# A bias table repeated in two parts, value weights loaded over dead halves of the gate's operands, the gate's norm spread over more tiles

## What was changed

The table's DMA is split: rows 0 to 5 (heads 0 and 1) are repeated after the second halo piece instead of all 24 after the third, and rows 6 to 23 by a second DMA once the third unit of head 0 has its exponentials; the loads for head 2 wait for it. Value weights 0 and 2 are loaded as soon as the first halves of the gate's operands, whose memory they take, have been read; weight 1 and one halo block move up behind them, so the order on GpSimd's queue becomes 0, 2, 1, halo block 3, weight 3. The gate's layer norm of eight tiles is done at value tiles 1, 3, 6, 8, 11, 13, 15 and 18 instead of at every odd one of the first sixteen, and its second part on VectorE one tile later than its first.

```diff
--- before.py
+++ after.py
@@ -38,6 +38,9 @@
 
 OWN_T = list(range(16, 24))
 HALO_T = list(range(15, -1, -1))
+
+
+NORM_AT = {1: 0, 3: 1, 6: 2, 8: 3, 11: 4, 13: 5, 15: 6, 18: 7}
 V_ORDER = [(p, t) for p in range(4) for t in OWN_T] + [(p, t) for p in range(4) for t in HALO_T]
 V_SEQ = {pt: n for n, pt in enumerate(V_ORDER)}
 
@@ -709,10 +712,15 @@
                 for p in range(4):
                     for j, t in enumerate(OWN_T):
                         v_evac(p, t)
-                        if p < 2 and j % 2 == 1:
-                            c = 4 * p + j // 2
+                        if 8 * p + j in NORM_AT:
+                            c = NORM_AT[8 * p + j]
                             e.wait_ge(sg_var, c + 1)
                             e.sqrt(out=mv_b[:, c, 2:3], in_=mv_b[:, c, 2:3]).then_inc(sg_std, 1)
+
+                def repeat_table(r, n):
+
+                    e.dma_start(out=bass.AP(d_tz, r * TZROW, [[TZROW, n], [385, 128], [1, 384]]),
+                                in_=bass.AP(d_g, r * GROW, [[GROW, n], [0, 128], [1, 384]])).then_inc(tz_out, 16)
 
                 def qm_evacs(heads):
                     for h in heads:
@@ -725,16 +733,14 @@
                 for p in range(2):
                     for t in HALO_T:
                         v_evac(p, t)
+                e.wait_ge(g_out, 16)
+                repeat_table(0, 6)
                 for h in (1, 3):
                     name = ("km", h)
                     wait_full(e, name)
                     e.copy(out=KmT[:, h, :], in_=bank(name)[:, 0:256]).then_inc(free[PS[name][0]], 1)
                 for t in HALO_T:
                     v_evac(2, t)
-
-                e.wait_ge(g_out, 16)
-                e.dma_start(out=bass.AP(d_tz, 0, [[TZROW, 24], [385, 128], [1, 384]]),
-                            in_=bass.AP(d_g, 0, [[GROW, 24], [0, 128], [1, 384]])).then_inc(tz_out, 16)
                 for pi in range(2):
                     name = ("vm", pi, 1)
                     wait_full(e, name)
@@ -817,6 +823,8 @@
                     qk_evac(name)
                 for n, u in enumerate(SEQ):
                     exps(*u)
+                    if n == 2:
+                        repeat_table(6, 18)
                     for s in range(2):
                         if u[0] < 7:
                             for g in slots_of(n)[s][1]:
@@ -909,17 +917,9 @@
                                         op=ALU.mult).then_inc(consts, 1)
                     for j, t in enumerate(OWN_T):
                         v_evac(p, t)
-                        if p < 2 and j % 2 == 1:
-                            c = 4 * p + j // 2
+                        if 8 * p + j - 1 in NORM_AT:
+                            c = NORM_AT[8 * p + j - 1]
                             mv = mv_b[:, c, :]
-                            e.wait_ge(vg_ready, c + 1)
-                            e.bn_stats(out=stats_b[:, c, :], in_=vg[:, c, :]).then_inc(dve_step, 1)
-                            steps += 1
-                            e.wait_ge(dve_step, steps)
-                            e.bn_aggr(out=mv[:, 0:2], in_=stats_b[:, c, :]).then_inc(dve_step, 1)
-                            steps += 1
-                            e.wait_ge(dve_step, steps)
-                            e.tensor_scalar_add(out=mv[:, 2:3], in0=mv[:, 1:2], scalar1=LN_EPS).then_inc(sg_var, 1)
                             e.wait_ge(sg_std, c + 1)
                             e.reciprocal(out=mv[:, 2:3], in_=mv[:, 2:3]).then_inc(dve_step, 1)
                             steps += 1
@@ -932,6 +932,17 @@
                             e.wait_ge(dve_step, steps)
                             e.scalar_tensor_tensor(out=vln[:, c, :], in0=vg[:, c, :], scalar=mv[:, 2:3], in1=sgb[:, :],
                                                    op0=ALU.mult, op1=ALU.add).then_inc(vln_ready, 1)
+                        if 8 * p + j in NORM_AT:
+                            c = NORM_AT[8 * p + j]
+                            mv = mv_b[:, c, :]
+                            e.wait_ge(vg_ready, c + 1)
+                            e.bn_stats(out=stats_b[:, c, :], in_=vg[:, c, :]).then_inc(dve_step, 1)
+                            steps += 1
+                            e.wait_ge(dve_step, steps)
+                            e.bn_aggr(out=mv[:, 0:2], in_=stats_b[:, c, :]).then_inc(dve_step, 1)
+                            steps += 1
+                            e.wait_ge(dve_step, steps)
+                            e.tensor_scalar_add(out=mv[:, 2:3], in0=mv[:, 1:2], scalar1=LN_EPS).then_inc(sg_var, 1)
                         if p >= 2 and j % 2 == 1:
                             i = 2 * (j // 2) + (p - 2)
                             m = 4 * (p - 2) + j // 2
@@ -1202,8 +1213,12 @@
                         ks = slice(KG[s][0], KG[s][-1] + 1)
                         for pi in range(2):
                             cast(wsg[:, ks, pi * 256:(pi + 1) * 256], piece(d_winsg, pi)[:, ks, :]).then_inc(vg_in[s], 16)
+
+                wait_full(e, ("u", 0, 3, 1))
+                cast(ring[0][:, :, :], piece(d_winv, 0)).then_inc(ring_in[0], 16)
+                wait_full(e, ("vg", 0, 7))
+                cast(ring[2][:, :, :], piece(d_winv, 2)).then_inc(ring_in[2], 16)
                 wait_full(e, ("u", 1, 3, 1))
-                cast(ring[0][:, :, :], piece(d_winv, 0)).then_inc(ring_in[0], 16)
                 cast(ring[1][:, :, :], piece(d_winv, 1)).then_inc(ring_in[1], 16)
 
                 def load_xTh(tb):
@@ -1211,11 +1226,10 @@
                     for i in range(2):
                         cast(xTh[:, tb, 8 * i:8 * i + 8, :], v[:, 8 * i:8 * i + 8, :]).then_inc(xth_in[tb], 16)
 
-
+                load_xTh(3)
                 wait_full(e, ("vg", 1, 7))
-                cast(ring[2][:, :, :], piece(d_winv, 2)).then_inc(ring_in[2], 16)
                 cast(ring[3][:, :, :], piece(d_winv, 3)).then_inc(ring_in[3], 16)
-                for tb in (3, 2, 1):
+                for tb in (2, 1):
                     load_xTh(tb)
                 wait_free(e, ("rel", 2))
                 e.wait_ge(g_out, 16)
@@ -1349,6 +1363,8 @@
                         e.dma_start(out=xc0[:, :, :],
                                     in_=d_xo.ap().rearrange("(t p) c -> p t c", p=128)[:, :, 0:512]).then_inc(xc0_in, 16)
                     wait_full(e, ("pv", h, "r1", 3))
+                    if h == 1:
+                        e.wait_ge(tz_out, 32)
                     load_V1(h + 1)
                     wait_full(e, ("pv", h, "r4", 3))
                     load_V4(h + 1)
```

## The program it belongs to

```python
hcat = x @ w_in[l]
q_d, k_d, v_d, u_sg, v_sg, q_m = jnp.split(hcat, cuts, axis=-1)
# 8 heads, three patterns (window, dilation) = (128,1),(512,4),(2048,16)
bias = rel_bias[t5_bucket(jnp.maximum(steps, 0) * dilation)].transpose(2, 0, 1)
scores = einsum(q, k) * dh ** -0.5 + bias          # masked, softmax, times v
# gate: u * (tril(w_s) @ layer_norm(v) + b), v = gelu(v_sg), u = gelu(u_sg), chunks of 128
# 4 heads of cross-attention into 256 memory tokens
mix = concatenate([o_dil, o_sg, o_mem]) @ w_out[l]
x = layer_norm(DEEPNORM_ALPHA * x + mix, ln1_g[l], ln1_b[l])
f = (silu(x @ w_gate[l]) * (x @ w_up[l])) @ w_down[l]
x = layer_norm(DEEPNORM_ALPHA * x + f, ln2_g[l], ln2_b[l])
```

## Where the time went without the edit

| what | value |
|---|---|
| median of 3 runs (lowest to highest) | 1788.38 us (1656.27 to 1833.46) |
| profiled execution: time, span of its slowest core | 1661.08 us, 1659.5 us |
| spans of the eight cores | 1646.7 to 1659.5 us |
| TensorE busy | 1615.1 us, 97% of the span |
| VectorE, ScalarE, GpSimd busy | 508.2, 274.5, 102.1 us |
| DMA queue q10 (ScalarE's, the repeated table) | 3084 packets, 4.72 MB, 1.9% of 16 engines' span |
| `vd<-vst` stores | 96 of 64.0 KB, 15.4 us to landing (median) |

### Profiler output for the unedited kernel

The page is one execution under the profiler, slowest core; times in us unless marked ns, Lnnn a source line. Parts: engine busy times, 40 slices in busy tenths (PEclk is TensorE's granted clock), DMA queues, the critical chain, the costliest instruction groups (busy, mean ns, idle before and its releaser), DMA issues.

```text
span 1659.5 us, 26323 instructions; the slowest of 8 cores (1646.7 to 1659.5 us)
## 1 busy us (share of the span) xinstructions
PE 1615.1 (97%) x10646; PEld 989.6 (60%) x10646; DVE 508.2 (31%) x853; ACT 274.5 (17%) x474; POOL 102.1 (6%) x148
## 2 busy tenths in 40 slices
PE   7999996999999999999999999999999999999997
PEld 2588875455555555444444444444444478888886
DVE  0362100046556657981111111111111111111177
ACT  1310110144444342341000000000000000000000
POOL 4100000000000000000010010000000000000100
PEclk9999997999999999999999999999999999999999
DMA  9999878226767294446457485444444364486443
GB/s 143 144 173 171 157 131 108 57 49 123 139 128 138 75 305 123 157 140 127 77 88 134 76 125 98 76 77 76 77 76 77 51 202 72 71 118 93 89 152 129
DMA packets 157454, 191.82 MB, mean 116 GB/s; under 512 B 55023, under 2 KB 103919, under 8 KB 155800
## 3 DMA queue, kind: packets, MB, share of 16 engines
q0 software_dynamic: 67456, 125.58, 45.2%
q1 hardware_dynamic: 86796, 59.85, 12.7%
q10 hardware_dynamic: 3084, 4.72, 1.9%
HBM read 281.30 MB, written 39.10 MB: 193 GB/s over the span
## 4 chain that ended last, share of the span: by engine, by line
PE 91%; DVE 4%; issue 2%; DMA 2%; ACT 0%; POOL 0%; DVEq 0%; another core or an unknown queue 0%; ACTq 0%; POOLq 0%
PE psf L386 49%; PE psf L672 19%; PE psf L456 13%; PE psf L470 2%; PE psf L599 1%; DMA xTo<-xTo 1%; DMA ring<-winv 1%; PE psf L374 1%; DVE xr L1101 1%; PE psf L359 1%; DVE xr L1117 1%; PE psf L521 1%; PE psf L520 1%; DVE xr L1121 0%; PE psf L575 0%
## 5 line engine op out<-in xcount | busy, mean ns | idle before, releaser
L386 PE MATMUL psf<-x1T,gu 128*128 128x512 bf16 x2816 | 608.3, 379 | 1.8 <-ACT x1T L842 1.8
L386 PEld LDWEIGHTS psf<-x1T,gu 128*128 128x128 bf16 x2816 | 275.4, 98 | 333.5 <-issue 2.0
L1144 DVE TENSOR_TENSOR hTa<-psf,sgt 128x512 bf16<-128x512 f32 x58 | 40.1, 692 | 360.5 <-PE psf L386 360.5
L860 ACT ACTIVATE sgt<-psf 128x512 f32<-128x512 f32 x82 | 49.0, 597 | 517.4 <-PE psf L386 517.4
L386 PE MATMUL psf<-ring,xTh 128*128 128x256 bf16 x1024 | 115.2, 276 | 16.5 <-issue 14.6
L456 PE MATMUL psf<-xTh,ring 128*128 128x512 bf16 x512 | 126.1, 379 | 0.0
L456 PE MATMUL psf<-xTo,ring 128*128 128x512 bf16 x512 | 125.4, 379 | 0.0
L386 PEld LDWEIGHTS psf<-ring,xTh 128*128 128x128 bf16 x1024 | 101.3, 99 | 30.0 <-issue 16.9
L672 PE MATMUL psf<-wdB,hTa 128*128 128x256 bf16 x1024 | 117.0, 273 | 0.0
L672 PE MATMUL psf<-wdA,hTa 128*128 128x256 bf16 x1024 | 117.0, 273 | 0.0
L672 PEld LDWEIGHTS psf<-wdA,hTa 128*128 128x128 bf16 x1024 | 100.2, 98 | 11.8
(11 more groups left out here) (168 smaller groups left out, 1476.9 us busy)
## 6 DMA issues: line engine op xcount, KB each, us to landing
gu<-wgu POOLq DMA_DIRECT2D x44, 1024.0 KB, 8.1
wdA<-wd POOLq DMA_DIRECT2D x16, 704.0 KB, 14.1
wdB<-wd POOLq DMA_DIRECT2D x12, 704.0 KB, 15.5
xTh<-xTh POOLq DMA_DIRECT2D x8, 1024.0 KB, 49.0
ring<-winqk POOLq DMA_DIRECT2D x8, 1024.0 KB, 8.6
wob<-wout POOLq DMA_DIRECT2D x4, 2048.0 KB, 16.1
woc<-wob POOLq DMA_DIRECT2D x8, 1024.0 KB, 10.8
vd<-vst SPq DMA_DIRECT2D x96, 64.0 KB, 15.4
```

Source lines behind the costliest of these rows:

```text
L386: ins = e.matmul(ps[:, 0:width], lhsT=lhs(k), rhs=rhs(k), start=(k == 0), stop=(k == n - 1))
L860: e.activation(out=sg_of(n)[:, :], in_=bank(name)[:, :], func=AF.Silu).then_inc(free[PS[name][0]], 1)
L1144: e.tensor_tensor(out=hT_ap(f, slice(tb * 512, (tb + 1) * 512)), in0=bank(name)[:, :], in1=sg_of(n)[:, :], op=ALU.mult).then_inc(free[PS[n ...
```

## Expected

TensorE, busy 97% of the span, was taken as the bound; gap, clock and load savings of about 20 us put core 4 at 1640, but core 5, already at 1646.9 us, has less to lose: 1646 us, range 1634 to 1664.

## On the chip

The kernel now needs 1.2% more time.

The changed kernel is slower by 1.2%: 1679.64 us median of four runs (1676.05 to 1681.11), a ratio to the kernel before of 1.0116, 95% interval 1.0092 to 1.0141. The forecast was 1646 us, 0.9% faster.

A forecast was written before the change was run, and what follows sets the result against it.

The forecast's parts named there:

- the price of the moved DMA: Repeated table, 32 us of all sixteen engines: about 8 us left ahead of the gap's stage, 24 us moved under head 0.
- the table's new neighbours: Under head 0, the 24 us of table could hold up head 1's bias and value loads; no other loads named.
- the gap: Last halo piece, core 4: 14.6 us with no engine working, evacuations awaiting value stores behind table traffic; expected to go.
- The gain that was to follow from it: Core 4, last halo piece: gap of 14.6 us plus 2.7 us of clock loss go, 17.3 us in all.
- The prediction's own rival: Head 0's 24 us of table delay head 1's bias and value loads: 15 to 25 us, about 1680 us; slower: 0.06.
- The earlier loads: Earlier value weights and halo block: save at most TensorE's waits for them, 1.7 and 1.9 us.
- The norm: Spreading the gate's layer norm frees VectorE, but TensorE shows no wait for it: counted as nothing.

## Afterwards

### Why the prediction was wrong

**The main cause.** The bias table's first part, 1.18 MB, was moved to where the second pair of memory weights is being loaded, and it stayed in flight there for 51 us on the slowest core, because its outermost dimension has only 6 rows and so it ran on six of the sixteen DMA engines. A load of memory weights is spread over all sixteen and has landed when the last one is done: in the trace ten engines finish such a load together and the other six lag, by up to 24 us for the load that stands just ahead of them in the queue. The second load of memory weights landed 48.6 us after its issue, against 17.1 us before, and TensorE stood still for 17.0 us waiting for them (4.6 to 19.2 us by core), followed by a stretch at a lower granted clock. With the table whole again and all else of the change kept, the kernel took 1658.70 us, a ratio of 0.9995 to the kernel before (0.9934 to 1.0055), against 1.0116 with it. With the copies made the outermost dimension, the same bytes at the same places, the first part was through in 13 us on core 0, TensorE waited 0 to 4 us for the memory weights, and the ratio fell to 1.0034 (1.0009 to 1.0060). So about 0.8% of the 1.2%, some 14 us of about 1660, is the few engines' (1.0116 less 1.0034; the two intervals leave 0.5 to 1.2%).

**The step that failed: the price of the moved DMA.** The prediction shared the table's 32 us of engine time out in proportion to its rows, 8 us for the first part and 24 us for the second, as if all sixteen engines worked on each, and put the first part's effect on its new neighbours at nothing; so its sum came to 1646 us. The first part was in flight for 51 us and the second for 54 us on the slowest core. The engine time was right (the first part's packets took 123 us together, a sixteenth of which is 8); what was missing is how many engines share it. The trace of before already shows it: the whole table, priced at 32 us, is in flight there for 69 us on the slowest core. The Trainium skill, page DMA: Bandwidth & Descriptors, section on why a DMA increments its semaphore by 16 and not by 1, says that a DMA runs on the largest number of engines, up to 16, that divides the slowest dimension of both its patterns, which makes 6, 9 and 12 for 6, 18 and 24 rows, and that the last descriptor of each of these engines writes the semaphore. The traces agree: the queue carried 774, 2313 and 3084 packets for 768, 2304 and 3072 rows of data, and 784 and 2320 with the copies outermost, the extra ones of 4 bytes each; on the slowest core at most 8 packets of the first part were ever in flight together, against 22 then.

**The step left out: who else loads there.** The prediction looked for the table's new neighbours under the heads only. At the early place are two loads of memory weights, issued at 200.5 and 201.2 us on the slowest core of before, landed 11.0 and 17.0 us later and needed from 227.4 us on, so with 9 us and more to spare. With the first part on six engines they landed 42.0 and 48.6 us after their issue on the slowest core, far past that; with the copies outermost 24.2 and 30.9 us on core 0, just about in time. So the bytes alone use up the margin and the few engines overrun it. No row of the gap shows that; the landing times of the loads at the new place do.

**What was right: the gap.** The prediction held that the stop of 14.6 us in the last halo piece comes from the table's traffic ahead of the value stores and would go with the split. Five of the eight cores had it, with 4.7 to 14.6 us; it went on all of them, and it came back on three cores, with about 10 us each, when the table was made whole again.

**The gain that was to follow from it.** That was not there even without the collision: with the first part left at the old place, only the second moved into head 0, and weights and norm as before, the ratio was 0.9997 (0.9949 to 1.0045). The gap was gone there too, from 4.8 to 0.5 us in the mean of the cores, but the waits for values in the heads rose from 0.2 to 4.0 us, with 6.1 us on the slowest core, whose granted clock then was 0.91 over 20 us. The prediction's own rival, that the second part holds up head 1's loads for about 1680 us in all, was right in kind: TensorE waits up to 6.9 us for them after the change, not 15 to 25. That its 1680 us is close to the measured time is luck, as the larger wait is another.

**Value weights and norm.** The earlier loads were to save at most the waits of 1.7 and 1.9 us. Those waits went, but the weight of the second piece is now third in the queue, and TensorE waited 2.8 to 7.8 us for it instead. The norm was counted at nothing because TensorE showed no wait for it, which was so on core 4; on cores 1, 3, 5 and 7 of the same trace TensorE waited 2.5 to 5.4 us for evacuations ahead of 200 us. In the traces of kernels without the spread norm these waits reach 7.2 us on a core, in those with it 1.8 us at most, so the norm does seem to save them; its worth in time was not measured by itself. With the weights and the norm alone changed the ratio was 0.9995 (0.9934 to 1.0055): together nothing that can be measured.

**What stays open.** With copies outermost 0.3% of loss is left in the whole change (1.0009 to 1.0060) and none that can be measured in the split alone (0.9977 to 1.0039); these intervals overlap. In the trace of the whole change in that form the cores wait 2.5 to 5.6 us for the value weight of the second piece, and 3 to 7 us in all in head 0 and 1, while the second part is in flight or just behind it; which of them makes the 0.3% was not separated. The weights' order may have a part in it: with it alone changed the slowest of cores 4 to 7 took 1661.1 us in the median of nine runs, against 1654.6 us in six runs of the kernel before beside it. Whether the norm wins that back was not tested by itself.

### What to carry to other kernels

Price a DMA that is moved by how long it stays in flight, not by its bytes over all engines: look at the packets of its queue by windows, and if they trickle, look at the outermost dimension of its patterns and put one there that spreads (here 128 copies in place of 6 rows brought 51 us to 13). Then list the loads that are in flight at the new place, each one's landing and the moment of its first use, and not a median over loads of different stages; the one with the least slack says whether the move is free. And a gap that closes is worth only what the next stage does not ask back.

### What the runs showed of the hardware

A DRAM to DRAM copy of 768 packets of 1.5 KB and 6 of 4 bytes, with 6 rows outermost, was spread over 51 us on the slowest core, though it took 123 us of engine time in all; with 128 copies outermost, 16 packets of 4 bytes and 164 us of engine time, the same part took 13 us. Two loads of 1 MB on another queue landed 45.3 us after their issue in the median while the first form was in flight, 27.5 us with the copies outermost, and 13.8 us where the copy came later. Such a load ends with sixteen packets of 4 bytes: they came within about 2 us of each other without the copy, and the first ten within 0.8 us with the six-row copy in flight, the load landing 24 us behind those. The DMA engines' mean share was 0.75 in the last 10 us before the first of the two loads landed and 0.23 in the last 9 us before the second, against 1.07 before: a low mean share can go with a load that is held up by a few engines.
